# The SSM input projection and the latent of a hybrid decoder layer: three products of split fp32 in two matmuls, with both halves of a PSUM bank in use

**Profile.** The page is one execution under the profiler, slowest core; times in us unless marked ns, Lnnn a source line. Parts: engine busy times, 40 slices in busy tenths (PEclk is TensorE's granted clock), DMA queues, the critical chain, the costliest instruction groups (busy, mean ns, idle before and its releaser), DMA issues.

```text
span 2089.6 us, 34016 instructions
## 1 busy us (share of the span) xinstructions
PE 2064.9 (99%) x12431; PEld 1831.2 (88%) x12431; DVE 1298.3 (62%) x1837; ACT 1035.3 (50%) x1282; POOL 11.2 (1%) x24
## 2 busy tenths in 40 slices
PE   8999999999999999999999999999999999999997
PEld 8999999999988888998888878888888888888885
DVE  6777787777674444676555566566666665444565
ACT  5555555655664444345444455444444444444563
POOL 0000000000000000000000000000000000000000
PEclk9999999999999999999999999999999999999998
DMA  7665665656555655445555645656666566555553
GB/s 223 192 186 167 190 192 171 185 168 197 163 199 184 201 191 186 134 117 167 185 190 196 245 151 184 194 187 189 190 189 189 184 193 218 192 195 193 200 189 125
DMA packets 331859, 386.09 MB, mean 185 GB/s; under 512 B 25784, under 2 KB 247472, under 8 KB 330128
## 3 DMA queue, kind: packets, MB, share of 16 engines
q1 hardware_dynamic: 329408, 370.38, 56.1%
q0 software_dynamic: 2208, 14.58, 1.9%
q10 hardware_dynamic: 176, 0.20, 0.0%
HBM read 382.96 MB, written 2.16 MB: 184 GB/s over the span
## 4 chain that ended last, share of the span: by engine, by line
PE 98%; DVE 1%; ACT 0%; DMA 0%; issue 0%; DVEq 0%; SPq 0%; ACTq 0%
PE acc L468 16%; PE acc L639 14%; PE acc L640 14%; PE acc L641 14%; PE acc L448 10%; PE acc L449 9%; PE acc L450 9%; PE acc L470 8%; PE acc L576 1%; PE acc L768 1%; PE acc L701 1%; PE acc L702 1%; PE acc L723 0%; PE acc L562 0%; DMA x_tok<-x_in 0%; PE acc L858 0%
## 5 line engine op out<-in xcount | busy, mean ns | idle before, releaser
L1332 DVE TENSOR_TENSOR wlo<-raw,whi 128x1024 fp32r<-128x1024 f32 (+1 forms) x704 | 852.4, 1215 | 627.3 <-ACT whi L958 625.3
L958 ACT ACTIVATE whi<-raw 128x1024 fp32r<-128x1024 f32 (+1 forms) x704 | 735.8, 1051 | 697.5 <-PE acc L641 406.4
L468 PE MATMUL acc<-u,whi 128*128 128x512 f32 x1408 | 488.8, 394 | 1.7 <-DVE u L1867 1.7
L448 PE MATMUL acc<-u,whi 128*128 128x256 f32 x1424 | 409.9, 288 | 0.8 <-DVE u L1382 0.4
L449 PE MATMUL acc<-u,whi 128*128 128x256 f32 x1424 | 402.6, 283 | 0.0
L450 PE MATMUL acc<-u,wlo 128*128 128x256 f32 x1424 | 402.5, 283 | 0.0
L470 PE MATMUL acc<-u,wlo 128*128 128x256 f32 x1408 | 390.2, 277 | 0.0
L639 PE MATMUL acc<-whi,g 128*128 128x512 f32 x864 | 336.4, 389 | 0.0
L641 PE MATMUL acc<-whi,g 128*128 128x512 f32 x864 | 336.2, 389 | 0.0
L640 PE MATMUL acc<-wlo,g 128*128 128x512 f32 x864 | 336.1, 389 | 0.0
L468 PEld LDWEIGHTS acc<-u,whi 128*128 128x128 f32 x1408 | 264.0, 188 | 63.0 <-DVE u L1867 1.9
(11 more groups left out here) (276 smaller groups left out, 1565.0 us busy)
## 6 DMA issues: line engine op xcount, KB each, us to landing
raw<-w_in_in SPq DMA_DIRECT2D x208, 512.0 KB, 4.1
raw<-w_gate_in SPq DMA_DIRECT2D x88, 512.0 KB, 4.4
raw<-w_up_in SPq DMA_DIRECT2D x88, 512.0 KB, 4.2
raw<-w_down_in SPq DMA_DIRECT2D x88, 512.0 KB, 3.9
raw<-w_ssm_o_in SPq DMA_DIRECT2D x64, 512.0 KB, 4.5
raw<-w_in_in SPq DMA_DIRECT2D x64, 256.0 KB, 4.0
raw<-w_attn_o_in SPq DMA_DIRECT2D x32, 512.0 KB, 3.8
raw<-w_out_in SPq DMA_DIRECT2D x32, 512.0 KB, 4.4
```

The costliest lines, as they stand in the source:

```text
L448: T.matmul(o, wh, xh, start=start, stop=False, skip_group_check=True)
L468: T.matmul(bank(b), wh[:, j, i * P:i * P + P], src[:, kt, :, :].rearrange("p a s -> p (a s)"), start=start and j == 0, stop=False, skip_gr ...
L958: S.activation(whi[:, slot, 0:w], raw[:, slot, 0:w], ACT.Copy).then_inc(sem("hi_ready"), 1)
L1332: V.tensor_tensor(wlo[:, slot, 0:w], raw[:, slot, 0:w], whi[:, slot, 0:w].bitcast(F32), ALU.subtract) \
```

**Timings so far.**

| | before |
|---|---|
| time, median of 3 runs | 2095.79 us (2092.88 to 2096.87) |
| the profiled execution's own time | 2091.27 us |
| its span in the profile | 2089.6 us |
| TensorE (PE) busy | 99% of the span, granted clock 0.997 |
| VectorE (DVE) / ScalarE (ACT) busy | 62% / 50% of the span |
| chain that ended last | PE 98%, DVE 1% |
| projection with three matmuls (L448, L449, L450) | x1424 each, 10%, 9% and 9% of that chain |
| feed-forward with two matmuls (L468, L470) | x1408 each, 16% and 8% of that chain |
| Silu of x (L1016), once in each of the eight groups | first at 76.8 us, last at 526.0 us: 64.2 us a group |
| stretch 200 to 300 us (SSM groups) | PE 99.93, DVE 78.40, ACT 59.77 us busy of 100; granted clock 1.00 |
| stretch 1300 to 1400 us (feed-forward) | PE 100.00, DVE 61.10, ACT 47.80 us busy of 100; granted clock 1.00 |

**Task.**

```python
u = rms_norm(h, mix_norm_pre[i])
proj = u @ w_in[i]
c_q, c_kv, k_r, z, xbc, dt_raw, g_attn, g_ssm = split_cols(proj, IN_SPLITS)
...
# in the Mamba-2 branch
xbc = jax.nn.silu(causal_depthwise_conv(xbc, conv_w, conv_b))
xs, bm, cm = split_cols(xbc, (D_INNER, SSM_GROUPS * D_STATE, SSM_GROUPS * D_STATE))
...
y = y.reshape(b, s, D_INNER).astype(z.dtype) * jax.nn.silu(z)
...
# in the attention branch
q = (rms_norm(c_q, q_norm) @ w_uq).reshape(b, s, N_HEADS_MLA, QK_DIM)
kv = (rms_norm(c_kv, kv_norm) @ w_ukv).reshape(b, s, N_HEADS_MLA, QK_NOPE + V_DIM)
```

**Change tried.**

`chunk` now always takes the form with two matmuls; the 16 triples of `rope_dt_chunk` stay as they were. The result of a tile then lies in both halves of its bank. For each pair of tiles ScalarE copies the second halves to SBUF (`low_half`) and VectorE adds the first halves to the copy (`add_halves`); ScalarE's first tap of the convolution and VectorE's other taps read that sum from SBUF, one chunk number later on ScalarE. z is copied, added in place and then sent through Silu in place. The banks are given back to TensorE by the sum. The latents are treated in the same way (`c_low_half`, `add_c_halves`; their bodies are left out below).

```diff
+    both_halves = [ssm("both_0", [P, 2, SEQ]), at("both_1", [P, 2, SEQ], G0 + 30 * 2048)]
...
             for i, b in enumerate(banks):
                 for j, kt in enumerate(kts):
-                    if phase in ("ff", "dn"):
-                        T.matmul(bank(b), wh[:, j, i * P:i * P + P], src[:, kt, :, :].rearrange("p a s -> p (a s)"),
-                                 start=start and j == 0, stop=False, skip_group_check=True)
-                        last = T.matmul(bank(b)[:, 0:SEQ], wl[:, j, i * P:i * P + P], src[:, kt, 0, :],
-                                        start=False, stop=stop and j == len(kts) - 1, skip_group_check=True)
-                        continue
-                    last = mm3(bank(b)[:, 0:SEQ], wh[:, j, i * P:i * P + P], wl[:, j, i * P:i * P + P],
-                               src[:, kt, 0, :], src[:, kt, 1, :],
-                               start and j == 0, stop and j == len(kts) - 1)
+                    T.matmul(bank(b), wh[:, j, i * P:i * P + P], src[:, kt, :, :].rearrange("p a s -> p (a s)"),
+                             start=start and j == 0, stop=False, skip_group_check=True)
+                    last = T.matmul(bank(b)[:, 0:SEQ], wl[:, j, i * P:i * P + P], src[:, kt, 0, :],
+                                    start=False, stop=stop and j == len(kts) - 1, skip_group_check=True)
             last.then_inc(sem("chunk_done"), 1)
...
                     if q == 0 and not head:
-                        pe.wait_ge(sem("conv_done"), it * 6 - 4)
+                        pe.wait_ge(sem("raw_sum"), it * 3 - 2)
                     if q in (1, 2) and not head:
-                        pe.wait_ge(sem("z_act"), it)
+                        pe.wait_ge(sem("z_sum"), it)
                     if q == 3:
-                        pe.wait_ge(sem("conv_done"), it * 6 + 4)
+                        pe.wait_ge(sem("raw_sum"), it * 3 + 2)
                     if q == 4:
-                        pe.wait_ge(sem("conv_done"), it * 6 + 6)
+                        pe.wait_ge(sem("raw_sum"), it * 3 + 3)
...
-                pe.wait_ge(sem("conv_done"), GROUPS * 6 - 4)
+                pe.wait_ge(sem("raw_sum"), GROUPS * 3 - 2)
             if k == 0 and q in (1, 2):
-                pe.wait_ge(sem("z_act"), GROUPS)
+                pe.wait_ge(sem("z_sum"), GROUPS)
             if k == 0 and q == 3:
-                pe.wait_ge(sem("c_lo"), 2)
+                pe.wait_ge(sem("raw_sum"), GROUPS * 3 + 1)
...
-        def conv_first(it, tiles, banks):
-
-            for t, b in zip(tiles, banks):
-                S.activation(xs[:, t, :], bank(b)[:, 0:SEQ], ACT.Identity,
+        def low_half(it, pair, b):
+
+            S.activation(both_halves[pair % 2][:, :, :], psum[:, b:b + 2, SEQ:2 * SEQ], ACT.Copy) \
+                .then_inc(sem("raw_cp"), 1)
+
+        def conv_first(it, pair, tiles):
+
+            act.wait_ge(sem("raw_sum"), it * 3 + pair + 1)
+            for i, t in enumerate(tiles):
+                S.activation(xs[:, t, :], both_halves[pair % 2][:, i, :], ACT.Identity,
                                  scale=gp_main[:, 18 + t:19 + t], bias=gp_main[:, 24 + t:25 + t]) \
                                      .then_inc(sem("conv_acc"), 1)
 
             head = isinstance(it, int)
             if c_ == 6:
                 group_end(*(("bc", 0, 3) if head else ("ssm", it, 3)))
+                low_half(it, 0, 0 if head else 4)
+            if c_ == 7:
                 act.wait_ge(sem("gpm"), it + 1)
                 if not head:
                     act.wait_ge(sem("cb_mm"), it)
-                conv_first(it, (4, 5), (0, 1) if head else (4, 5))
+                conv_first(it, 0, (4, 5))
             if c_ in (10, 14):
                 i = (c_ - 10) // 4
                 group_end("ssm", it, 7 + 4 * i)
+                if i:
+                    act.wait_ge(sem("conv_done"), it * 6 + 2)
+                low_half(it, 1 + i, 4 if head and i == 0 else 2 * i)
+            if c_ in (11, 15):
+                i = (c_ - 11) // 4
                 if not head:
                     act.wait_ge(sem("y_skip"), it * 4 + (2 * i - 2))
-                conv_first(it, (2 * i, 2 * i + 1), (4, 5) if head and i == 0 else (2 * i, 2 * i + 1))
+                conv_first(it, 1 + i, (2 * i, 2 * i + 1))
...
                 group_end("ssm", it - 1, 19)
                 act.wait_ge(sem("ssm_lo"), it - 1 + CREDIT["ssm_lo"])
-                S.activation(z[:, :, :], psum[:, 0:4, 0:SEQ], ACT.Silu).then_inc(sem("z_act"), 1)
+                S.activation(z[:, :, :], psum[:, 0:4, SEQ:2 * SEQ], ACT.Copy).then_inc(sem("z_cp"), 1)
+            if c_ == 3:
+                act.wait_ge(sem("z_sum"), it)
+                S.activation(z[:, :, :], z[:, :, :], ACT.Silu).then_inc(sem("z_act"), 1)
...
-        def conv_rest(it, pair, tiles, banks):
+        def add_halves(it, pair, b):
+
+            dve.wait_ge(sem("raw_cp"), it * 3 + pair + 1)
+            t = both_halves[pair % 2]
+            V.tensor_tensor(t[:, :, :], psum[:, b:b + 2, 0:SEQ], t[:, :, :], ALU.add).then_inc(sem("raw_sum"), 1)
+
+        def conv_rest(it, pair, tiles):
 
             for k, a in enumerate((2, 1, 0)):
-                for i, (t, b) in enumerate(zip(tiles, banks)):
+                for i, t in enumerate(tiles):
                     if k == 0:
                         dve.wait_ge(sem("conv_acc"), it * 6 + (2 * pair + i + 1))
                     else:
                         dve.wait_ge(sem("conv_tap"), it * 12 + (4 * pair + 2 * (k - 1) + i + 1))
                     sh = 3 - a
-                    ins = V.scalar_tensor_tensor(xs[:, t, sh:SEQ], bank(b)[:, 0:SEQ - sh],
+                    ins = V.scalar_tensor_tensor(xs[:, t, sh:SEQ], both_halves[pair % 2][:, i, 0:SEQ - sh],
                                                  gp_main[:, 6 * a + t:6 * a + t + 1], xs[:, t, sh:SEQ],
                                                  ALU.mult, ALU.add)
                     ins.then_inc(sem("conv_done" if k == 2 else "conv_tap"), 1)
...
+            if c_ == 6:
+                add_halves(it, 0, 0 if head else 4)
             if c_ == 7:
-                conv_rest(it, 0, (4, 5), (0, 1) if head else (4, 5))
+                conv_rest(it, 0, (4, 5))
+            if c_ == 10:
+                add_halves(it, 1, 4 if head else 0)
             if c_ == 11:
-                conv_rest(it, 1, (0, 1), (4, 5) if head else (0, 1))
+                conv_rest(it, 1, (0, 1))
+            if c_ == 14:
+                add_halves(it, 2, 2)
             if c_ == 15:
-                conv_rest(it, 2, (2, 3), (2, 3))
+                conv_rest(it, 2, (2, 3))
...
+            if c_ == 2:
+                dve.wait_ge(sem("z_cp"), it)
+                V.tensor_tensor(z[:, :, :], psum[:, 0:4, 0:SEQ], z[:, :, :], ALU.add).then_inc(sem("z_sum"), 1)
```

More of the change, by code:

```diff
@@ L665, in so_iter @@
                 by_tokens("so", it, c_, (2, 3), g, 2 * c_ - 16, c_ == 8, c_ == 23)
-        pe.wait_ge(sem("c_lo"), 6)
+        pe.wait_ge(sem("raw_sum"), GROUPS * 3 + 3)
         so_iter(0)
@@ L1060, in _, with c_low_half, split_c @@
                 ssm_main(it, c_)
-        def split_c(q):
+        def c_low_half(q):
             group_end("cq", 0, 4 * q + 3)
             b = (4, 0, 2, 4)[q]
+            if q:
+                act.wait_ge(sem("c_lo"), 2 * q)
+            S.activation(both_halves[0][:, :, :], psum[:, b:b + 2, SEQ:2 * SEQ], ACT.Copy).then_inc(sem("raw_cp"), 1)
+        def split_c(q):
+            act.wait_ge(sem("raw_sum"), GROUPS * 3 + q + 1)
             for i in range(2):
@@ L1068, in split_c @@
                 col = (V_QN if t < 4 else V_KVN) + t % 4
-                S.activation(c[:, t, 0, :], bank(b + i)[:, 0:SEQ], ACT.Identity, scale=pv[:, col:col + 1]) \
+                S.activation(c[:, t, 0, :], both_halves[0][:, i, :], ACT.Identity, scale=pv[:, col:col + 1]) \
                     .then_inc(sem("c_hi"), 1)
@@ L1072, in split_c @@
                 act.wait_ge(sem("accq"), ACCQ[q])
-            S.activation(sqc, psum[:, b:b + 2, 0:SEQ], ACT.Square).then_inc(sem("c_sq"), 1)
+            S.activation(sqc, both_halves[0][:, :, :], ACT.Square).then_inc(sem("c_sq"), 1)
         for c_ in range(20):
@@ L1078, in _ @@
             if c_ in (6, 10, 14, 19):
-                split_c((6, 10, 14, 19).index(c_))
+                c_low_half((6, 10, 14, 19).index(c_))
+            if c_ in (7, 11, 15, 19):
+                split_c((7, 11, 15, 19).index(c_))
         def so_gate(it):
@@ L1591, in _, with add_c_halves @@
                 ssm_main(it, c_)
+        def add_c_halves(q):
+            b = (4, 0, 2, 4)[q]
+            t = both_halves[0]
+            dve.wait_ge(sem("raw_cp"), GROUPS * 3 + q + 1)
+            V.tensor_tensor(t[:, :, :], psum[:, b:b + 2, 0:SEQ], t[:, :, :], ALU.add).then_inc(sem("raw_sum"), 1)
         def split_c(q):
-            b = (4, 0, 2, 4)[q]
             dve.wait_ge(sem("c_sq"), q + 1)
@@ L1598, in split_c @@
                 col = (V_QN if t < 4 else V_KVN) + t % 4
```

(4 more changed lines are left out.)

**Estimate beforehand.** TensorE was taken to bound the kernel where the change acts: 20.6 us saved on 1408 triples, less 3 us given back at eight group starts, leaves 17.6 us, so 2078 us (2072 to 2088).

**Effect.** The edit hardly moved the run time (-0.32%).

The changed kernel took 2086.93 us (median of 7 runs, 2086.75 to 2088.78) beside 2092.88 us for the kernel before (median of 7 runs, 2091.38 to 2096.98): 6.0 us less, a ratio of 0.9968 with a 95% interval of 0.9957 to 0.998. It is faster, as forecast, and by a third of the forecast 17.6 us. The time itself lies inside the forecast 2072 to 2088 us, near its upper end. That is the width of the range and not a sign that the working held: the forecast took its 17.6 us off a median of three runs, 2095.79 us, and off 2092.88 us they would have made 2075.3 us. The profiled executions took 2086.75 us (span 2085.1) and 2091.27 us (span 2089.6).

A forecast was written before the change was run, and what follows sets the result against it.

The forecast's parts named there:

- forecast 17.6 us: Whole kernel: 20.6 us saved on 1408 triples, less 3 us given back at group starts, leaves 17.6 us on the path.
- TensorE sets the time in the projection: SSM groups: TensorE is busy 99.93 of 100 us, and the chain of waits is matmul after matmul.
- the change saves only what a triple costs beyond its 768 columns: Projection: two 256-column matmuls and two loads become one 512-column matmul with one load; columns stay the same, 20.6 us saved.
- the copies and adds fit beside TensorE: SSM groups: adds cost VectorE about 3.3 us, busy 78 of 100 us, in a group shrinking from 64 to 62 us.
- The other way that the forecast named: Group starts: adds and hand-overs delay low weights, some 3 us in eight groups, 24 us, 2099 us; slower by over 0.2%: 0.03.
- the price of the pair: Projection: triple 0.361 us, pair 0.347 us from nine pairs at 1349.81 to 1352.93 us; 0.0146 us saved per triple, 20.6 us.
- The wait at the start of a group: Group starts: TensorE already waits 0.24 us for low weights; about 0.35 us given back in each of eight groups, 3 us.
- eight chunks of TensorE against this chain: Before a group start: TensorE's eight chunks save 0.93 us, while the chain of norm, Silu of x and splits shortens less.

**Why the prediction was wrong in size.**

Right: TensorE sets the time in the projection, the change saves only what a triple costs beyond its 768 columns, and the kernel gets faster. Right in size too: in the SSM groups the copies and adds fit beside TensorE. The other way that the forecast named, 3 us of new waits in each group from these hand-overs, did not come: with the old three matmuls and the new copies and adds, the projection lasted 563.98 us against 563.96 us before.

**The main cause: the price of the pair was taken from the feed-forward, and the projection doesn't run at that price.** The forecast took 0.361 us for a triple and 0.347 us for a pair, 14.6 ns saved on each of 1408, 20.6 us. Measured in the projection itself, waits left out, a triple took 359.4 ns and a pair 351.0 ns: 8.4 ns each, 11.8 us. That is 8.8 us of the 11.6 us between the forecast gain (17.6 us) and the measured one (6.0 us). A pair has two paces, 346.7 ns and about 353.5 ns. All of the feed-forward but its first chunk runs at the first; of an SSM group, the chunks 1 to 3 and 15 to 19 do, the chunks 0 and 4 to 14 run at the second. The mean lies 4.3 ns over the quick pace, 6.1 us over 1408 pairs. The rest is that the triple was read 1.9 ns too dear, 2.6 us: it was taken from eight triples in one uninterrupted stretch, with times to a hundredth of a microsecond, and such a stretch runs at 360.0 ns.

Which pace a chunk gets is set by what TensorE did before it. With one small matmul of zeros ahead of each chunk, four chunks of a group turned slow and six turned quick, to the same two values, while the work of ScalarE and VectorE beside them stayed as it was. The feed-forward of this kernel is interrupted three times by side matmuls, all before 1261 us, and then kept one pace to its end at 1729 us; the SSM groups have seven such interruptions each. The old triple hardly knew this choice: its mean lay between 358 and 360 ns in every chunk. What inside TensorE makes the two paces is open; the traces show only when they change.

The Trainium skill ("TensorE: Matmul & The Clock Gate", Back-to-back issue gap) has the spacing of a stream of loads and matmuls set by both of them together; the trace is in line with it, with 120 ns for 256 columns and their load. Its cycle table for isolated matmuls (262 for 256 columns, 518 for 512) would give at 2.4 GHz 328 ns for a triple and 325 ns for a pair, an estimate, and a gain of 3.5 us in all; here the measurement decides, with 359.4 and 351.0 ns.

**The wait at the start of a group: right in kind, and near in size partly by luck.** The forecast gave back 0.35 us in each of eight groups, 3 us. From the last matmul of a group to the first of the next TensorE now stands 0.83 us where it was 0.32 us: 0.51 us in each of seven, 3.6 us. The chain of waits of the changed kernel shows what it waits for (start, length, what):

```profile
320.48 1.06 ACT whi L954
...
321.56 1.28 ACT L1046
...
323.29 1.28 ACT L1048
...
325.03 0.43 DVE rs L1588
...
326.82 1.28 DVE z L1597 x3
...
329.19 1.05 ACT whi L954
...
331.41 1.23 DVE g L1602
...
332.94 1.05 ACT whi L954
334.02 1.24 DVE wlo L1353
335.30 0.51 PE acc L468
```

It is the norm of the previous group (table loads, Ln, Exp, Newton steps, scaling), the low part of g and the first split, 14.8 us from the end of chunk 14 to the first matmul of the next group. Before the change it was as long, from 323.78 us (the first matmul behind chunk 14) to 338.55 us (the timeline, then the chain of the kernel before):

```profile
323.78 0.47 PE L448 MATMUL acc<-u,whi 128*128 128x256 f32 x1
```

```profile
338.55 0.39 PE acc L448
```

The forecast set eight chunks of TensorE against this chain, 0.93 us saved, and let the chain shorten by part of that. In fact five chunks lie beside it, the quick ones 15 to 19; they save 0.50 us (14.21 to 13.71 us), the chain did not shorten at all, and the wait took all of it back. The two misses largely cancel. With the Newton steps, 1.4 us, cut out of the chain, the wait was gone and the projection 5.0 us shorter; the same cut took 2.1 us off the projection before the change. With the cut in both kernels the change is worth 10.7 us in place of 6.0 us: this wait is a real second loss, and not the main one.

**Overlooked: the hand-over of the last latents.** The forecast looked at the SSM groups only. Behind the latents there is one dependence with no slack: copy, add, high part, squares, low part and sums follow one another on ScalarE and VectorE before TensorE can sum the squares over the partitions. It waits 2.2 us there, once, where it didn't before. The run with the old matmuls and the new copies shows the same 2.2 us, so it comes from the copies and adds, not from the pace. With the Newton steps of the last group's norm cut it fell to 0.9 us, so it hangs too on when VectorE is done with that norm. To move the norms' matmuls by one chunk did not help: TensorE then waited 2.9 us for the low weights that VectorE makes after the sums, and the kernel took 2091.3 us where the changed one took 2086.9 us, a part of it for 3.4 us at the lower clock.

The sum with these terms: 11.8 - 3.6 - 2.3 = 5.9 us, against 6.0 us measured. Of the 11.6 us between forecast and result, 8.8 us are the two prices, 2.3 us the latents, and 0.6 us the wait at the start of a group.

**What to carry to other kernels.**

- A price read in one stage is a price of that stage. Where an instruction pair is to be moved into a stage with other work between its chunks, expect another pace; and when the gain is a few per cent of the price, average over hundreds of instructions, not over eight.
- When the bounding engine gets faster, every chain beside it that had just enough slack becomes a wait. List the hand-overs with their slack at each boundary, also at the one-time boundary behind the loop, and add the new steps to each.
- A cut in the suspected chain, made in the kernel before and after, tells the chain's share from the rest; moving the waiting instruction does not help while the engine that feeds it is late.

**What the runs showed of the hardware that was not expected.**

A pair of a 512-column and a 256-column matmul with its two weight loads has two steady paces at a granted clock of 1.00, 346.7 ns and 353.3 ns. In the slow one the distances from pair to pair repeat as about 361, 349 and 350 ns; in the quick one they are 346 and 347 ns, or alternate between 350 and 343 ns. The pace holds for as long as the stream is not interrupted, in the feed-forward over hundreds of microseconds, and can change at any interruption: a wait, transposes, or one small matmul of 12 columns.

TensorE's granted clock fell to its lower level (1.2 GHz) for 3.4 us at a time (once 6.8 us), in the profiles of this study none to two times in a run: near 10 us from the start of the kernel, beginning between 1231 and 1263 us, and, in the run with the later norms, 1.1 us behind a wait of 2.9 us. Such a stretch of 3.4 us costs 1.4 to 1.7 us. The profile of the kernel before has none, those of the changed one and of the variants have one or two. In one execution of the kernel with the later norms the mean granted clock was 0.751, and it took 2551.23 us; one execution of the kernel before without the Newton steps did the same, at 2550.96 us.
